# Conditioning rows split between the differential attention and the state-space scan

## What was changed

The eight rows 16 to 23 are made in two objects of four. The first four are passed to the differential attention, which so takes three score banks and gives bank 3 to the rows; the other four stay in the first four steps of the scan. The positions of the rows in an attention follow from the number of items: with 8 items and 4 rows they come behind iterations 2, 4, 6 and 8; in layer 0, with 32 items and 5 rows, behind 4, 10, 16, 22 and 28 where it was 4, 9, 14, 19 and 24.

```diff
--- before.py
+++ after.py
@@ -837,7 +837,8 @@
             s_tr, s_pT, s_pv, s_o, s_c = (self.sem(st, n) for n in ("prob_transposed", "prob_T_ready", "pv_done", "o_ready", "dve_chain"))
             SB, TB, OB = 0, 4, 6
             scores_in = 3 if rows else 4
-            row_after = {5 * k + 4: k for k in range(rows.count)} if rows else {}
+            every = len(items) // rows.count if rows else 0
+            row_after = {every * k + every // 2 + 1: k for k in range(rows.count)} if rows else {}
 
             with nc.Block() as block:
                 if rows:
@@ -2074,15 +2075,15 @@
                 adt = self.sb(s1, "a_dt", [P, NT, 2 * SH])
                 skip = self.sb(s1, "skip", [P, SH])
                 gain = self.sb(s1, "ssd_gain", [P, SI])
-                self.diff_attention(dq, dk, dv, mixed, dt, adt, conv, xs, bm, skip, gain)
-                rows = self.modulation(16, 8, banks=(7,))
+                self.diff_attention(dq, dk, dv, mixed, dt, adt, conv, xs, bm, skip, gain, self.modulation(16, 4, banks=(3,)))
+                rows = self.modulation(20, 4, banks=(7,))
                 self.clear_semaphores()
                 w_out = self.plan_out(1, NL)
                 self.ssd(z, dt, adt, conv, xs, bm, skip, gain, mixed, rows)
             self.carry.close()
             self.experts(1, lat, mixed, w_out, held)
 
-    def diff_attention(self, dq, dk, dv, mixed, dt, adt, conv, xs, bm, skip, gain):
+    def diff_attention(self, dq, dk, dv, mixed, dt, adt, conv, xs, bm, skip, gain, rows):
         nc, a = self.nc, self.a
         init = 0.8 - 0.6 * math.exp(-0.3)
         HD = 2 * DH
@@ -2160,7 +2161,7 @@
                                   "k": [kT[:, h, :] for m in range(2)],
                                   "v": [dv[:, s, h * DV:(h + 1) * DV] for s in range(NT)]})
                     outs.append(o[:, t, h, :])
-            self.attention(items, lambda i: outs[i])
+            self.attention(items, lambda i: outs[i], rows)
             self.grouped_norm(o, DH, DV, [sub[:] for _ in range(DH)], lambda t, g: mixed[:, t, SI + g * DV:SI + (g + 1) * DV])
 
     def grouped_norm(self, x, groups, size, gains, dst):
@@ -2287,7 +2288,8 @@
                         if i + 1 < len(steps):
                             first_half(i + 1)
                         second_half(i)
-                        rows.product(pe, i)
+                        if i < rows.count:
+                            rows.product(pe, i)
 
                 @block.scalar
                 def _(act):
@@ -2297,9 +2299,8 @@
                         if n >= 2:
                             act.wait_ge(s_seg, ys.index(i) + 1)
                             act.activation(segs[:, i % 2, :, :], segs[:, i % 2, :, :], ACT.Exp).then_inc(s_sx, 1)
-                        if i:
+                        if 0 < i <= rows.count:
                             rows.copy_out(act, i - 1)
-                    rows.copy_out(act, len(steps) - 1)
 
                 @block.vector
                 def _(dve):
```

## The computation

```python
silu_c, silu_cc = silu(c), silu(c_ctx)
for i in range(2):
    shift1, scale1, gate1, shift2, scale2, gate2 = split(silu_c @ ada_w[i] + ada_b[i], 6)    # and again with silu_cc
    u = rms_norm(h, norm_mix_pre[i]) * (1 + scale1) + shift1
    ...
    h = h + gate1 * rms_norm(o, norm_mix_post[i])            # o: the mixer's output
    v = rms_norm(h, norm_ffn_pre[i]) * (1 + scale2) + shift2
    h = h + gate2 * rms_norm(moe_ffn(v, ...), norm_ffn_post[i])

# the mixer of layer 1
def one_block(qi):                                           # differential attention, 128 queries
    s = einsum('bqhmd,bshmd->bmhqs', qi, k) * scale
    p = softmax(s, axis=-1)
    w = p[:, 0] - lam * p[:, 1]
    return einsum('bhqs,bshe->bqhe', w, v)
yf = ssd_scan(..., forward); yb = ssd_scan(..., backward)    # chunks of 128 tokens, state 8 x 64 x 128
o = concat([ssd_out(yf, yb), diff_out(o_d)]) @ w_out
```

## Where the time went without the edit

| | |
|---|---|
| median of three runs | 2287.41 us |
| profiled execution, its own time | 2287.94 us |
| span in the profile | 2286.1 us |
| mean granted TensorE clock | 0.886 |
| PE (TensorE) busy | 1791.4 us, 78% |
| DVE (VectorE) busy | 752.4 us, 33% |
| ACT (ScalarE) busy | 437.0 us, 19% |
| POOL (GpSimd) busy | 296.6 us, 13% |
| 1402 to 1463 us (differential attention and its norm) | PE busy 35.91, DVE 25.50, ACT 22.42 us, clock 0.81, DMA share 0.00 |
| 1485 to 1530 us (scan, steps with rows) | PE busy 32.89, DVE 18.18, ACT 6.33 us, clock 0.69, DMA share 0.43 |
| 1530 to 1577 us (scan, rest) | PE busy 35.85, DVE 22.25, ACT 7.29 us, clock 0.80, DMA share 0.26 |

### Its profile

The page is one execution under the profiler, slowest core; times in us unless marked ns, Lnnn a source line. Parts: engine busy times, 40 slices in busy tenths (PEclk is TensorE's granted clock), DMA queues, the critical chain, the costliest instruction groups (busy, mean ns, idle before and its releaser), DMA issues. The chain is left out here.

```text
span 2286.1 us, 24465 instructions
## 1 busy us (share of the span) xinstructions
PE 1791.4 (78%) x7176; PEld 863.4 (38%) x7176; DVE 752.4 (33%) x2448; ACT 437.0 (19%) x963; POOL 296.6 (13%) x416
## 2 busy tenths in 40 slices
PE   2674989978999999999947995575868777876871
PEld 0242655444444444444414443333433322322320
DVE  0215343354333333333326424343332212221214
ACT  2112545211111111111112113212101111111111
POOL 2100112001122211112100000022011111111110
PEclk8796999979999999999978997676879988988986
DMA  6400534306699999999976200244259999999995
GB/s 224 168 23 7 183 112 137 156 19 242 242 411 407 412 388 395 381 400 387 377 297 233 110 4 9 108 150 137 89 230 410 385 392 401 399 399 401 390 386 199
DMA packets 137149, 582.99 MB, mean 255 GB/s; under 512 B 27520, under 2 KB 29440, under 8 KB 84096
## 3 DMA queue, kind: packets, MB, share of 16 engines
q1 hardware_dynamic: 112736, 531.85, 58.9%
q0 software_dynamic: 24352, 50.38, 5.7%
HBM read 572.09 MB, written 47.81 MB: 271 GB/s over the span
## 5 line engine op out<-in xcount | busy, mean ns | idle before, releaser
L1588 PE MATMUL ps<-ring,x_T 128*128 128x512 f32 x576 | 267.0, 618 | 14.0 <-DMA ring<-in_exp_w_up 12.1
L1591 PE MATMUL ps<-ring_more,x_T 128*64 128x512 f32 x512 | 226.5, 595 | 1.4 <-DMA ring_last<-in_exp_w_up 1.4
L1591 PE MATMUL ps<-ring_last,x_T 128*64 128x512 f32 x512 | 226.6, 595 | 0.0
L1591 PE MATMUL ps<-ring,x_T 128*64 128x512 f32 x480 | 132.8, 715 | 112.7 <-DMA ring<-in_exp_w_up 112.7
L1709 DVE TENSOR_TENSOR hidden<-silu,ps 128x256 f32<-128x256 f32 x83 | 34.9, 421 | 422.7 <-ACT silu L1777 422.7
L1588 PEld LDWEIGHTS ps<-ring,x_T 128*128 128x128 f32 x576 | 110.4, 197 | 142.8 <-issue 142.7
L1777 ACT ACTIVATE silu<-ps 128x256 f32<-128x256 f32 x83 | 31.9, 385 | 690.4 <-PE ps L1591 435.4
L1519 POOL TENSOR_TENSOR held<-const 128x1 f32<-128x1 f32 x172 | 33.8, 198 | 915.7 <-ACT y L1823 874.3
L1823 ACT ACTIVATE y<-ps 128x512 f32<-128x512 f32 x166 | 90.1, 594 | 251.8 <-PE ps L1613 146.2
L1610 PE MATMUL ps<-ring,hidden_T 128*128 128x512 f32 x288 | 129.7, 593 | 0.0
L1713 DVE COPY hidden_T<-ps 128x256 f32<-128x256 f32 x83 | 35.2, 424 | 263.9 <-PE ps L1598 263.9
(11 more groups left out here) (358 smaller groups left out, 2493.5 us busy)
## 6 DMA issues: line engine op xcount, KB each, us to landing
ring<-in_exp_w_gate SPq DMA_DIRECT2D x64, 1024.0 KB, 11.0
ring<-in_exp_w_up SPq DMA_DIRECT2D x64, 1024.0 KB, 16.1
ring<-in_exp_w_down SPq DMA_DIRECT2D x64, 1024.0 KB, 22.5
ring<-in_ada_w SPq DMA_DIRECT2D x24, 2048.0 KB, 9.4
ring_more<-in_exp_w_gate SPq DMA_DIRECT2D x32, 1024.0 KB, 10.7
ring_more<-in_exp_w_up SPq DMA_DIRECT2D x32, 1024.0 KB, 18.8
ring_more<-in_exp_w_down SPq DMA_DIRECT2D x32, 1024.0 KB, 7.3
ring_last<-in_exp_w_gate SPq DMA_DIRECT2D x32, 1024.0 KB, 15.2
```

Of the source, the lines that this page charges most:

```text
L1588: mm = pe.matmul(ps[:, GUB, :], xT[:, of.j, c, :], gu[of.quarters[0]][:, c, :, :], start=(c == 0), stop=(c == KC - 1))
L1591: mm = pe.matmul(ps[halves[h], GUB, :], xT[:, of.j, c, halves[h]], gu[q][:, c, :, :], start=(c == 0), stop=(c == KC - 1))
```

## Measured

New time over old: 1.0041, so close to no change.

The changed kernel takes 2295.84 us (median; 2284.82 to 2304.59) where the kernel before takes 2285.89 us in the same rounds: a ratio of 1.0041, 95% interval 1.0026 to 1.0056. The medians differ by 9.95 us and the ratio stands for 9.4, so it is about 9.5 us slower. The profiled execution took 2304.59 us (span 2302.8), at the slow end of its own runs, so the two traces differ by more (16.7 us) than the medians.

What follows compares the result with a forecast made beforehand. The prediction took a chain passed between TensorE, VectorE and ScalarE as the bound, not engine time or bandwidth. Its sum was 2287.4 + 18 - 13.6 = 2291.8; it predicted 2291 us, range 2279 to 2303.

Steps and rivals of the forecast that it cites:

- the attention of layer 0 only spaces its rows wider, no change: Layer 0's attention: its rows are only spaced wider, which adds nothing to the time.
- a row in the differential attention lies on the path with its whole length: Differential attention: a row after an item's values delays the next scores by its whole length; 17 us taken for rows.
- the last row's addition: End of the differential attention: the last row's addition on GpSimd costs 1 us more.
- The three score banks: Differential attention: three score banks cost nothing to speak of, as the third score back is long exponentiated.
- what the scan gives back: Scan: with four rows fewer it becomes shorter by a net 13.6 us.
- The tail: End of the scan: 6.5 us saved of the 8.75 in which VectorE waits for GpSimd's last row.
- The fourth row's sum: Scan: this sum moves into its own step and costs 0.72 + 1.25 = 2.0 us.
- the steps without rows: Scan: steps losing their rows save 3.8 us in each of two middle steps, about 1.5 in the seventh.
- the balance of layer 1: Differential attention and scan together: 18 us added in the attention against 13.6 us net taken from the scan.
- The forecast's strongest rival: Attention and scan: 14 us added, 6 won back by TensorE's clock, 15 saved, giving 2280 us; no separate chance given.

## Looking back

### Why the prediction held in its range and missed the cause

**Main cause.** The kernel became slower by about 9.5 us (2295.84 against 2285.89 us) because of a side effect in layer 0, not because of the rows that were moved in layer 1. The new formula for the rows' positions also put the last row of layer 0's second attention behind iteration 28 instead of 24. The queue that issues the DMAs stores that row before it asks for the output product's weights, so these were issued at 399.63 instead of 387.84 us, 3.0 of the 11.8 us having been lost before layer 0's attentions; the product starts 15 us after that issue in either kernel, and TensorE stood idle for 7.74 us ahead of it instead of 1.50. The old positions in that attention alone took the changed kernel from 2300.38 to 2289.57 us (ratios to the kernel before of 1.0049 and 1.0010); the new positions alone, without any row moved, made the kernel before 0.31% slower; and the weights issued earlier, with the late rows kept, brought the changed kernel back to the kernel before (ratio 0.9982, interval 0.9957 to 1.0007).

**The step that failed: "the attention of layer 0 only spaces its rows wider, no change".** It put this term of the sum at nothing. It counted the rows, of which there are as many as before, and not what stands behind the last of them in the queue. What the runs showed in its place is 0.31% with the new spacing alone (2294.69 us against 2288.51) and about 9 us between the changed kernel and the one with the second attention's rows put back. The trace before had the warning: the output product already idled 1.5 us, and began 15.09 us after its weights were issued, with the attention ending in between. So there was no slack at all, and every microsecond by which the last row moved later was due in full, less what the later end of the attention took. That end itself moved by 1.6 us (from the first transpositions of layer 0's attention to those behind the second, 173.5 us where it was 171.9).

**Right: a row in the differential attention lies on the path with its whole length.** Predicted were 18 us, 17 for the rows and 1 for the last row's addition. The attention went from 64.3 to 81.2 us, 16.9 more, and the wait for VectorE between two items stayed at 2.36 us. The four rows took 15.7 us between TensorE's instructions on either side of them, and the wait ahead of the scan grew from 9.98 to 11.06 us: 16.8 of the 16.9. The three score banks cost nothing that shows: the first four score maps took 3.82 us in one stretch, where they took 3.67 with four banks.

**Right in kind, sized too small: what the scan gives back.** Predicted were 13.6 us; it was 15.9 (115.9 to 99.95). The tail, VectorE's wait for the last row, gave 8.2 us, as it fell from 8.75 to 0.54 us, where 6.5 had been taken: too much had been set aside for the change of stage. The fourth row's sum, moved into its own step, cost 2.6 us (2.0 predicted), and the steps without rows gave 6.8 and not 9.1 (from the products behind the fourth row to the end of the scan, 66.1 us became 51.2, of which the tail is 8.2). The other 3.5 us fell in the first four steps, whose work is unchanged: they took 42.6 us up to the fourth row's product, and 46.1 before. That goes with TensorE's clock and not with the change: the granted clock of this stretch was 0.66, and 0.61 before, and TensorE's busy time 27.3 and 30.1 us. So the balance of layer 1 was 1.0 us in this pair of traces and not 4.4, and the moved rows by themselves, with layer 0 untouched, took 2282.99 us against 2288.51.

**What the traces leave open.** Attention and scan of layer 1 in the eight traces, in microseconds, from the first scores to the first scan product and from there to the first operation behind the scan, worked out from their start times. The first three kernels have all eight rows in the scan, the other five have four in the attention; "changed, again" is the changed kernel on another chip, "weights early" the changed kernel with the output weights issued earlier, and "second attention as before" the changed kernel with the old positions in layer 0's second attention alone. "Whole run" is the time of the profiled execution.

```
kernel                                      attention   scan     sum   whole run
before                                         64.3     115.9   180.2    2287.9
new spacing alone                              64.3     109.1   173.4    2289.7
new spacing in the first attention alone       59.7     116.7   176.4    2292.2
changed                                        81.2     100.0   181.2    2304.6
changed, again                                 81.3      93.1   174.4    2300.6
moved rows alone                               76.9      91.3   168.2    2279.2
weights early                                  81.3     103.4   184.7    2298.0
second attention as before                     81.3      92.0   173.2    2292.1
```

The first three have a mean of 176.7 us, the other five 176.3: the attention 17.6 us more, the scan 18.0 less. But the five have the same instructions in this part and lie between 168.2 and 184.7 us, the first three between 173.4 and 180.2; the changed kernel alone gave 181.2 and 174.4. So whether the move is worth a few microseconds either way can't be read from single traces. The times say 0.9979 for the moved rows with all of layer 0 as before, and 1.0010, with an interval across 1, where layer 0's first attention kept the new positions; the two kernels ran on different chips, each against its own runs of the kernel before. The spacing alone (+0.31%) and the move alone (-0.21%) don't add up to the 0.41 and 0.49% measured for both together; the intervals are wide enough to bridge most of that, but a share of the clock in it isn't excluded.

**The forecast's strongest rival** was that the added products keep TensorE's clock up in the attention, win 6 us back and so bring the kernel to 2280 us; it took 2295.84. The traces don't show that the rows raise the clock. From the first scores to the first scan product the granted clock was 0.81 in four of the five traces with rows in this attention (81.2 or 81.3 us) and 0.89 in the fifth, with the moved rows alone (76.9 us); in the three without rows it was 0.78 twice (64.3 us) and 0.86 once (59.7 us). A higher clock is worth 4 to 5 us here, but it came in one execution of either sort, and nothing here says what brings it.

That the time fell inside the range of 2279 to 2303 us is partly luck: the forecast of 2291 us counted on a loss of 4.4 us in layer 1, where the trace has 1.0, and this stood in for a part of the loss in layer 0 that wasn't seen.

### What to carry to other kernels

When a helper's schedule is made general, list every caller whose numbers change, and for each of them what is queued behind the last piece of work that moves. A load of weights that stands in program order behind a store of a late result inherits its lateness; look for the product that starts a constant time after its load was issued, since it has no slack left. Here the two halves of the weights needed only free slots of the ring, and with their issue moved ahead by one and two rows the product had no wait left, though the last row was as late as before. Another way was not run: TensorE waits for both halves although its first product reads only the first, which landed 9.8 us after its issue where the second took until 15.0.

The Trainium skill says this of the queue in "DMA: Bandwidth & Descriptors", section "Anatomy of one DMA — SWDGE (gpsimd) path": DMA engines don't wait on semaphores, the wait happens on the issuing sequencer ahead of dispatch. The traces, whose DMAs are issued by SyncE, agree: the weights were issued at 387.84 and 399.63 us, each right behind the two stores that begin at 382.09 and 393.89 and end 0.05 us earlier, and at 377.93 and 392.72 us once that order was changed.

### What the runs showed of the hardware

- Two 2 MB loads issued 0.6 us apart landed 9.6 to 9.8 us and 14.3 to 14.4 us after their issues in seven traces, and the product that waits for both began between 14.96 and 15.12 us after the first issue. In the kernel before the DMA rate rose from 161 to 425 GB/s over that time. Issued 14.8 us apart, either load took 9.6 to 9.7 us.
- TensorE's clock can fall around a wait for a load, and then the product behind it is slower. In the second execution of the changed kernel, after 8.70 us without work the first 16 instructions of the output product took 9.45 us, where they took 7.10 after 1.50 us and 7.03 with no wait: a part of them ran at the lower of the clock's two levels, 1.2 GHz and not 2.4. The length of the wait doesn't decide it alone. In four traces the clock had fallen ahead of the wait, as the transposition in front of it took 1.82 to 1.94 us and not 1.13, and the product then took 8.96 and 9.01 us after waits of 7.77 and 7.74 us, and 9.26 and 9.31 after 0.72 and 0.79. The Trainium skill describes clock losses around waits for DMA in "TensorE: Matmul & The Clock Gate", section "HAM oscillation — how this bites in real kernels"; the 9.45 us agree with it, while in the other four cases the clock fell before the wait for the load began.
- The same instructions in the scan took 99.95 us in one execution of the changed kernel, at a granted clock of 0.65, and 93.1 in another, at 0.72, and executions of one kernel spread by 14 to 25 us. In this scan TensorE was busy for 67.4 of 99.95 us and waited for other engines in between, and its clock took a different course from run to run, so a balance of a few microseconds between two such stages needs many runs.
